# Rounding distances, first transfers and the gate and val projections of a hybrid block on eight cores

**Profiler page.** One profiled execution on the slowest core, in us unless ns is written; L12 is line 12 of the kernel. 1 busy time (PEld: TensorE's weight loads), 2 busy tenths in 40 slices (PEclk: granted clock), 3 DMA queues, 4 the chain that ended last, 5 costly groups with the idle time before them and its releaser, 6 DMA issues.

```text
span 308.9 us, 4148 instructions; the slowest of 8 cores (302.6 to 308.9 us)
## 1 busy us (share of the span) xinstructions
PE 286.6 (93%) x1544; PEld 254.5 (82%) x1544; DVE 229.4 (74%) x286; ACT 206.2 (67%) x317; POOL 0.7 (0%) x6
## 2 busy tenths in 40 slices
PE   7899984299999999999999999999999999999892
PEld 6899873199999999999999888888888888888682
DVE  1353130799998489999989796594869999989684
ACT  2162117999588998757698464528888887777353
POOL 0000000000000000000000000000000000000000
PEclk9999999578888888888888888888889999999998
DMA  7999999999995468877888797433787999999001
GB/s 168 339 329 336 335 350 333 348 338 342 333 292 208 150 262 248 295 275 275 282 276 283 270 277 243 152 122 136 272 273 247 290 327 339 345 328 290 15 0 68
DMA packets 11972, 80.24 MB, mean 260 GB/s; under 512 B 1456, under 2 KB 1584, under 8 KB 2608
## 3 DMA queue, kind: packets, MB, share of 16 engines
q1 hardware_dynamic: 11808, 79.97, 78.2%
q10 hardware_dynamic: 144, 0.01, 0.0%
HBM read 79.45 MB, written 0.52 MB: 259 GB/s over the span
## 4 chain that ended last, share of the span: by engine, by line
PE 81%; DMA 13%; DVE 3%; issue 1%; ACT 1%; SPq 0%; DVEq 0%; ACTq 0%
PE main L1076 16%; PE main L1101 16%; PE main L1071 16%; PE main L1070 16%; DMA raw<-weights 13%; PE main L1114 3%; PE main L1120 3%; PE main L1113 3%; PE turn L1126 2%; PE main L1156 1%; DVE w_lo L762 1%; PE turn L1163 1%; PE main L1136 1%; PE main L1142 1%; PE main L1137 1%
## 5 line engine op out<-in xcount | busy, mean ns | idle before, releaser
L762 DVE TENSOR_TENSOR w_lo<-raw,w_hi 128x2048 fp32r<-128x2048 f32 x56 | 127.3, 2285 | 18.9 <-ACT w_hi L500 18.9
L500 ACT ACTIVATE w_hi<-raw 128x2048 fp32r<-128x2048 f32 x56 | 106.5, 1912 | 38.4 <-DMA raw<-weights 22.7
L1101 PEld LDWEIGHTS main<-u,raw 128*128 128x128 f32 x448 | 64.4, 215 | 1.9 <-issue 0.9
L1101 PE MATMUL main<-u,raw 128*128 128x130 f32 (+1 forms) x448 | 64.9, 311 | 0.5 <-DMA raw<-weights 0.5
L1070 PE MATMUL main<-w_hi,u_hi 128*128 128x512 f32 x128 | 55.5, 434 | 2.0 <-ACT w_hi L500 2.0
L1071 PE MATMUL main<-w_hi,u_lo 128*128 128x512 f32 x128 | 53.6, 419 | 0.0
L487 ACT ACTIVATE tap_products<-glu,param 128x128 f32<-128x128 f32 x152 | 48.1, 391 | 5.0 <-PE main L1101 3.2
L1076 PE MATMUL main<-w_lo,u_hi 128*128 128x512 f32 x128 | 38.5, 428 | 9.3 <-DVE w_lo L762 9.3
L1076 PEld LDWEIGHTS main<-w_lo,u_hi 128*128 128x128 f32 x128 | 26.8, 211 | 15.8 <-DVE w_lo L762 10.1
L750 DVE SCALAR_TENSOR_TENSOR conv_b<-glu,param,conv_b 128x128 f32<-128x128 f32 x88 | 25.8, 347 | 16.1 <-ACT conv_b L481 13.1
L1070 PEld LDWEIGHTS main<-w_hi,u_hi 128*128 128x128 f32 x128 | 26.5, 207 | 7.1 <-ACT w_hi L500 2.4
(11 more groups left out here) (175 smaller groups left out, 325.5 us busy)
## 6 DMA issues: line engine op xcount, KB each, us to landing
raw<-weights SPq DMA_DIRECT2D x71, 1024.0 KB, 7.8
raw<-weights SPq DMA_DIRECT2D x2, 512.0 KB, 8.3
mem_cols<-mem_t SPq DMA_DIRECT2D x1, 1024.0 KB, 22.2
mem_rows<-mem SPq DMA_DIRECT2D x1, 1024.0 KB, 31.9
xt<-x_t SPq DMA_DIRECT2D x2, 316.0 KB, 5.7
x_res<-x_own SPq DMA_DIRECT2D x1, 512.0 KB, 9.7
final_gain<-final_g SPq DMA_DIRECT2D x1, 512.0 KB, 14.5
out<-out_rows SPq DMA_DIRECT2D x2, 256.0 KB, 2.6
```

What stands on the lines that cost most here:

```text
L500: act.activation(w_hi[:, m % HI_SLOTS, :], raw[:, n % RAW_SLOTS, :], ACT.Copy).then_inc(hi_done, 1)
L762: dve.tensor_tensor(w_lo[:, n % RAW_SLOTS, :], raw[:, n % RAW_SLOTS, :], w_hi[:, m % HI_SLOTS, :].bitcast(F32), ALU.subtract).then_inc(lo_ ...
L1101: last = pe.matmul(into[:, b, :], raw[:, c % RAW_SLOTS, cols], rows[:, at, first:WIN], start=at == 0 and b == 0, stop=at == KB - 1 and b = ...
```

**Timings so far.**

- time, median of 3 runs: 310.47 us (310.46 to 311.95)
- the profiled execution: 310.73 us, span of its slowest core 308.9 us
- TensorE busy: 286.6 us, 93% of the span
- VectorE busy: 229.4 us, 74%
- ScalarE busy: 206.2 us, 67%
- DMA: 80.24 MB, mean 260 GB/s
- granted TensorE clock in 40 slices: `9999999578888888888888888889999999998` (tenths)

**Task.**

```python
u = rmsnorm(h, norm_g[l])
proj = jnp.einsum("bsd,de->bse", u, w_in[l])          # 12 projections of 1024 columns
(b_a, c_a, xin_a, z_a, val_b, gate_b, z_b, q_x, z_x, g_a, g_b, g_x) = jnp.split(proj, SPLIT_POINTS, axis=-1)

ya = b_a * causal_dwconv(c_a * xin_a, conv_a_w[l])    # 3 taps
ya = jnp.einsum("bsc,cd->bsd", jax.nn.silu(z_a) * ya, w_out_a[l])

yb = val_b * jax.nn.sigmoid(gate_b)
yb = causal_dwconv(yb, conv_b_w[l]) + conv_b_b[l]     # 31 taps
yb = jax.nn.silu(layernorm(yb, ln_b_g[l], ln_b_b[l]))
yb = jnp.einsum("bsc,cd->bsd", jax.nn.silu(z_b) * yb, w_out_b[l])

mem_n = rmsnorm(mem, mem_norm_g[l])                   # 256 rows
yx = memory_cross_attention(q_x, mem_n, w_kv[l])      # 4 heads
yx = jnp.einsum("bsc,cd->bsd", jax.nn.silu(z_x) * yx, w_out_x[l])

merged = jax.nn.sigmoid(g_a) * ya + jax.nn.sigmoid(g_b) * yb + jax.nn.sigmoid(g_x) * yx
h = h + jnp.einsum("bsd,de->bse", merged, w_o[l])
return rmsnorm(h, final_g)
```

**Change tried.**

- Gate and val, all pairs but the first, are split like other chunks. TensorE multiplies `w_hi` by a tile that holds the high and the low parts of u side by side (2 x 158 columns, one bank for each block of 128 channels), and then `w_lo` by the high part. ScalarE copies the low columns out and VectorE adds them.
- ScalarE's distances fall from 5 to 1, 2, 3 or 4 chunks in the stages of gate, val, g_a and the keys, VectorE's from 3 to 1 or 2.
- x^T and the first weight chunk come in one transfer each instead of two halves, and the sums of squares run before the first gate pair instead of inside it.
- The transfer of memory's rows moves from behind chunk 8 to behind chunk 19, that of its columns from behind chunk 5 to behind chunk 7; memory's norm is computed later accordingly.
- The order of chunks, the convolution's steps for each chunk, the buffers and the warm-up products (12 to 17) are adapted.

```diff
--- before.py
+++ after.py
@@ -56,16 +56,15 @@
 
 
 
-CHUNK_ORDER = ([("gate", 0, 0), ("val", 0, 0)]
-               + [("gate", 0, 1), ("g_a", 0, 0), ("val", 0, 1), ("g_a", 0, 1),
-                  ("gate", 1, 0), ("g_a", 1, 0), ("val", 1, 0), ("g_a", 1, 1),
-                  ("gate", 1, 1), ("z_b", 0, 0), ("val", 1, 1), ("z_b", 0, 1)]
-               + [("k", 0, 0), ("z_b", 1, 0), ("k", 0, 1), ("z_b", 1, 1),
-                  ("k", 1, 0), ("z_a", 0, 0), ("k", 1, 1), ("z_a", 0, 1)]
-               + [("c_a", 0, 0), ("z_a", 1, 0), ("x_a", 0, 0), ("z_a", 1, 1),
-                  ("c_a", 0, 1), ("b_a", 0, 0), ("x_a", 0, 1), ("b_a", 0, 1),
-                  ("c_a", 1, 0), ("b_a", 1, 0), ("x_a", 1, 0), ("b_a", 1, 1),
-                  ("c_a", 1, 1), ("x_a", 1, 1)]
+CHUNK_ORDER = ([("gate", 0, 0), ("val", 0, 0), ("gate", 0, 1), ("val", 0, 1), ("g_a", 0, 0),
+                ("gate", 1, 0), ("g_a", 0, 1), ("val", 1, 0), ("g_a", 1, 0),
+                ("gate", 1, 1), ("g_a", 1, 1), ("val", 1, 1), ("z_b", 0, 0)]
+               + [("k", 0, 0), ("z_b", 0, 1), ("k", 0, 1), ("z_b", 1, 0),
+                  ("k", 1, 0), ("z_b", 1, 1), ("k", 1, 1), ("z_a", 0, 0)]
+               + [("c_a", 0, 0), ("z_a", 0, 1), ("x_a", 0, 0), ("z_a", 1, 0),
+                  ("c_a", 0, 1), ("z_a", 1, 1), ("x_a", 0, 1), ("b_a", 0, 0),
+                  ("c_a", 1, 0), ("b_a", 0, 1), ("x_a", 1, 0), ("b_a", 1, 0),
+                  ("c_a", 1, 1), ("b_a", 1, 1), ("x_a", 1, 1)]
                + tiles("q", "v", "z_x") + in_turns("out_a", "g_x")
                + [("g_b", 0, 0), ("g_b", 0, 1), ("g_b", 1, 0), ("out_x", 0, 0), ("g_b", 1, 1), ("out_x", 0, 1),
                   ("out_x", 1, 0), ("out_x", 1, 1)] + tiles("out_b")
@@ -74,8 +73,9 @@
 CHUNK_AT = {chunk: c for c, chunk in enumerate(CHUNK_ORDER)}
 
 
-WHOLE = ("gate", "val", "c_a", "x_a")
-SPLIT_CHUNKS = [c for c, (kind, _, _) in enumerate(CHUNK_ORDER) if kind not in WHOLE]
+WHOLE = ("c_a", "x_a")
+WHOLE_CHUNKS = [("gate", 0, 0), ("val", 0, 0)]
+SPLIT_CHUNKS = [c for c, chunk in enumerate(CHUNK_ORDER) if chunk[0] not in WHOLE and chunk not in WHOLE_CHUNKS]
 SPLIT_AT = {c: m for m, c in enumerate(SPLIT_CHUNKS)}
 
 
@@ -97,7 +97,7 @@
 PRODUCT_SLOTS = 4
 
 CONV_FROM = CHUNK_AT["val", 0, 1]
-CHUNK_STEPS = {"gate": (7, 3), "val": (7, 3), "g_a": (3, 2), "z_b": (3, 2), "k": (9, 5), "c_a": (6, 4), "x_a": (6, 4),
+CHUNK_STEPS = {"gate": (3, 1), "val": (3, 1), "g_a": (3, 2), "z_b": (3, 2), "k": (9, 5), "c_a": (7, 5), "x_a": (7, 5),
                "z_a": (3, 2), "b_a": (3, 2), "q": (3, 1), "v": (6, 3)}
 
 
@@ -110,7 +110,7 @@
     return sum(conv_steps(n)[0] for n in range(c + 1))
 
 
-WARM_UP = 12
+WARM_UP = 17
 
...
@@ -169,8 +169,9 @@
         u = sbuf("u", [P, KB, WIN], at=at)
         q_rows = sbuf("q_rows", [P, D], at=at)
         y_x_hi = sbuf("y_x_hi", [P, KB, TOK], F32R, at=at)
-        u_hi = sbuf("u_hi", [P, KB, TOK], F32R)
-        u_lo = sbuf("u_lo", [P, KB, TOK], F32R)
+        u_parts = sbuf("u_parts", [P, KB, 2 * WIN], F32R)
+        u_hi = u_parts[:, :, HALO:WIN]
+        u_lo = u_parts[:, :, WIN + HALO:2 * WIN]
         glu = sbuf("glu", [P, KB, WIN])
         conv_b = sbuf("conv_b", [P, KB, TOK])
 
...
 
-        pair_banks = {"gate": (0, 2), "val": (1, 3), "c_a": (0, 2), "x_a": (1, 3)}
+        pair_banks = {"gate": (0, 0), "val": (2, 2), "c_a": (0, 2), "x_a": (1, 3)}
 
         def one_bank(kind, n):
             return main[:, bank[kind, n], :]
@@ -276,6 +278,13 @@
 
         def two_banks(kind, n):
             return main[:, bank[kind, n]:bank[kind, n] + 2, :]
+
+        def split_pair_banks(kind, columns):
+            first = pair_banks[kind][0]
+            return main[:, first:first + PAIR, columns]
+
+        rounded_columns = slice(0, WIN)
+        low_columns = slice(WIN, 2 * WIN)
 
         def pair_bank(kind, j):
             width = WIN if kind in ("gate", "val") else WIN_A
...
 
-            def load_xt(f):
-                rows = slice(f * KB // 2, (f + 1) * KB // 2)
-                sp.dma_start(xt[:, rows, :], x_t[:, rows, :]).then_inc(xt_loaded[f], 16)
-
-            load_xt(0)
-            sp.dma_start(raw[:, 0, first_half], weights[0][:, first_half]).then_inc(first_half_loaded, 16)
-            load_xt(1)
-            sp.dma_start(raw[:, 0, second_half], weights[0][:, second_half]).then_inc(raw_loaded[0], 16)
-            for c in range(1, 4):
+            sp.dma_start(xt[:], x_t).then_inc(xt_loaded, 16)
+            for c in range(0, 3):
                 load(c)
             sp.dma_start(param[:], params).then_inc(param_loaded, 16)
-            for c in range(4, 6):
+            for c in range(3, 8):
                 load(c)
             sp.dma_start(mem_cols[:], mem_t).then_inc(mem_cols_loaded, 16)
-            for c in range(6, 9):
+            for c in range(8, 20):
                 load(c)
             sp.dma_start(mem_rows[:], mem).then_inc(mem_rows_loaded, 16)
-            for c in range(9, CHUNKS - 8):
+            for c in range(20, CHUNKS - 8):
                 load(c)
             sp.wait_ge(pv_done, 1)
             sp.dma_start(x_res[:], x_own).then_inc(resid_loaded, 16)
@@ -516,23 +516,27 @@
             act.dma_start(gains[:], norm_gains).then_inc(gain_loaded, 16)
             act.wait_ge(fills, 1)
...
-            act.activation(u_hi[:], u[:, :, HALO:WIN], ACT.Copy).then_inc(u_hi_done, 1)
-
-            def gate_pair(j):
-                past(pair_at("gate", j), 5 if j else 1)
-                if j == 0:
-                    act.wait_ge(gate_scaled, 1)
-                if j >= 2:
-                    act.wait_ge(glu_done, j - 1)
-                act.activation(gate[:, j % 2, :, :], pair_bank("gate", j) if j else gate[:, 0, :, :],
-                               ACT.Sigmoid).then_inc(gate_done, 1)
+            act.activation(u_parts[:, :, 0:WIN], u[:], ACT.Copy).then_inc(u_hi_done, 1)
+
+            def gate_pair(j, ahead):
+                past(pair_at("gate", j), ahead)
+                if j >= 1:
+                    act.wait_ge(gate_scaled, j)
+                    act.activation(gate_low[:], split_pair_banks("gate", low_columns), ACT.Copy).then_inc(gate_low_done, 1)
+                act.wait_ge(gate_scaled, j + 1)
+                act.activation(gate[:], gate[:], ACT.Sigmoid).then_inc(gate_done, 1)
+
+            def val_pair(j, ahead):
+                past(pair_at("val", j), ahead)
+                act.wait_ge(glu_done, j)
+                act.activation(val[:], split_pair_banks("val", low_columns), ACT.Copy).then_inc(val_low_done, 1)
 
...
-            gate_pair(0)
-            past(pair_at("val", 0), 2)
-            gate_pair(1)
-            row_past("g_a", 0, 0)
-            past(pair_at("val", 1), 5)
+            gate_pair(0, 1)
+            past(pair_at("val", 0), 1)
+            gate_pair(1, 1)
+            val_pair(1, 1)
+            row_past("g_a", 0, 0, 2)
+            gate_pair(2, 2)
+            row_past("g_a", 0, 1, 2)
+            gate_a_rows(0)
+            val_pair(2, 2)
+            row_past("g_a", 1, 0, 2)
             mem_round(range(KB // 2))
-            row_past("g_a", 0, 1)
-            gate_a_rows(0)
-            gate_pair(2)
+            gate_pair(3, 2)
+            row_past("g_a", 1, 1, 2)
+            gate_a_rows(1)
             mem_round(range(KB // 2, KB))
-            row_past("g_a", 1, 0)
-            past(pair_at("val", 2), 5)
+            val_pair(3, 3)
+            row_past("z_b", 0, 0, 2)
...
+            dve.wait_ge(u_done, 1)
+            low_part(u_parts[:, :, WIN:2 * WIN], u[:], u_parts[:, :, 0:WIN], u_hi_done, 1, u_lo_done)
             x_rstd_pair = x_rstd[:].unsqueeze(1).to_broadcast([P, PAIR, WIN])
             dve.wait_ge(chunk_done, pair_at("gate", 0) + 1)
-            dve.tensor_tensor(gate[:, 0, :, :], pair_bank("gate", 0), x_rstd_pair, ALU.mult).then_inc(gate_scaled, 1)
-            dve.wait_ge(u_done, 1)
-            low_part(u_lo[:], u[:, :, HALO:WIN], u_hi[:], u_hi_done, 1, u_lo_done)
-            split_to(pair_at("val", 0))
+            dve.tensor_tensor(gate[:], pair_bank("gate", 0), x_rstd_pair, ALU.mult).then_inc(gate_scaled, 1)
             dve.wait_ge(chunk_done, pair_at("val", 0) + 1)
-            dve.tensor_tensor(val_scaled[:], pair_bank("val", 0), x_rstd_pair, ALU.mult).then_inc(val_scaled_done, 1)
-            dve.wait_ge(val_scaled_done, 1)
-            dve.wait_ge(gate_done, 1)
-            dve.tensor_tensor(glu[:, 0:PAIR, :], val_scaled[:], gate[:, 0, :, :], ALU.mult).then_inc(glu_done, 1)
-
-            def glu_pair(j):
-                past(pair_at("val", j), 3)
+            dve.tensor_tensor(val[:], pair_bank("val", 0), x_rstd_pair, ALU.mult).then_inc(val_done, 1)
+
+            def glu_product(j):
+                dve.wait_ge(val_done, j + 1)
                 dve.wait_ge(gate_done, j + 1)
-                dve.tensor_tensor(glu[:, PAIR * j:PAIR * j + PAIR, :], pair_bank("val", j), gate[:, j % 2, :, :],
-                                  ALU.mult).then_inc(glu_done, 1)
```

(222 more changed lines are left out.)

73 lines of the change are left out of this document (20 added, 53 removed).

**Predicted.** VectorE was taken to set the stage up to the key products, its work reaching 63 us and the stage ending near 66 instead of 79.3. The sum 310.5 - 13 + 3 gave 300.5 us, range 293 to 308.

**Outcome.** New time over old: 0.966, so faster.

The changed kernel took 300.41 us (median of 4 runs, 299.64 to 301.19) against 310.76 us for the kernel before in the same comparison: ratio 0.966, 95% interval 0.9622 to 0.9698. The forecast was 300.5 us in a range of 293 to 308. The profiled execution took 300.08 us, with a span of 298.3 us on its slowest core against 308.9. Runs in which one die took clearly longer than the other at a lower granted clock are left out of the ratios.

A forecast was written before the change was run, and what follows sets the result against it.

The forecast's parts named there:

- The wait of 9 us that would go: Before the product at 59.86 us: the shorter distances take away the 9 us that matmuls with low parts wait.
- The key stage 13 us earlier: Stage ahead of the key products: what ended at 79.3 us would end near 66, 13 us earlier.
- VectorE then sets the stage: Ahead of the key products: VectorE's splits, taps, sums and mem_lo, from 21 us on, add up to 63 us.
- Pairs from 5.2 to 4 to 4.5 us: Last six gate and val pairs: each drops from 5.2 us (16 products in four passes) to 4 to 4.5.
- What the three passes are worth: Gate and val: shorter pairs, but six more chunks to round, 6 x 1.91 us on ScalarE, 6 x 2.29 on VectorE.
- Three microseconds given back: Later stages: some 3 us go back, through about thirteen moved tap products and gained time running at eight tenths clock.
- First transfers and memory's rows: Early weight transfers: memory's rows, moved behind chunk 19, no longer hold back weights; no separate size given.

**Why the time was forecast right, and which steps were not.**

**Main cause.** The kernel became faster because ScalarE and VectorE no longer split chunks so far ahead in the first stage, and a wait of TensorE of 9.0 us in one piece went. Before, ScalarE rounded up to five chunks ahead, and as it works in order, the convolution's first taps stood behind roundings whose chunks had not landed. VectorE waited 13.1 us for these taps: 5.6 us of it were ScalarE's waits for transfers, and 3.8 us two roundings. TensorE waited 9.0 us for a subtraction that VectorE did only behind the taps. In the changed kernel VectorE's wait is 0.7 us, and TensorE has none for a subtraction there. Shorter distances put into the kernel before, with nothing else changed, gave 0.9723 of its time (interval 0.9708 to 0.9738). Distances of 4 and 3 put back into the changed kernel gave 1.0108, where the changed kernel itself had 0.9803 in another session. Both were measured where TensorE had nearly its full clock. In the session of the result, where the gain was larger (0.966), only the two kernels ran, and their traces carry the argument. The Trainium skill, "TensorE: Matmul & The Clock Gate", section "Architectural detail: the array is 16× 32×32, not 1× 128×128", says that ScalarE's and VectorE's queues are strictly first in, first out. The traces agree: with the long distances put back, the first taps ran right behind a rounding that had waited 5.05 us.

**A cost that the forecast left out.** It counted the 9 us wait, but not the clock behind it. In the kernel before TensorE came out of the wait at a granted clock of 0.50 and kept it until 65 us. Four products and a pair then took 2.08 and 5.87 us, against 1.05 for four such products at 0.81 and 4.31 for a pair at the full clock: an estimate of 2.6 us. The 11 us at 0.81 from 68 to 79 us cost it an estimated 2.1 us more. The changed kernel had no stretch at 0.50 before its key products, but some 25 us at 0.81 (20 to 31 and 43 to 57 us), an estimate of 4.8 us lost. So the clock took nearly the same from both, and that the time came out within 0.1 us of the forecast is in part this luck.

**The wait of 9 us that would go.** Right: TensorE's waits for roundings, subtractions and weights between 20 us and the keys fell from 11.8 to 0.4 us, its idle time over the whole span from 22.3 to 10.4.

**The key stage 13 us earlier.** The forecast had the first key product, less the part of z_b that moved behind it, 13 us earlier. Right in size: the first key product moved from 79.0 to 63.2 us, and with the 3.1 us of z_b that now stand behind it, 12.7 us were gained.

**"VectorE then sets the stage".** The forecast added up VectorE's work ahead of the key products, from 21 to 63 us. This step failed for the clock that was granted, and its 63 us agreed with the trace partly by chance. At a clock of 0.81 to 1.0 (mean 0.89 from 20 to 63 us) TensorE was busy 42.6 of 43 us. Its own work fills the stretch: six pairs of 4.1 to 4.7 us and five parts of about 3 us. VectorE was close behind, with 37 us busy. At the full clock VectorE and ScalarE do set part of it: the keys started at 63.7 us with TensorE waiting 4.1 us for splits, and at 60.2 in one run with all taps taken out of the stage. That is 3.5 us for work that the forecast had counted at about 9.

**Pairs from 5.2 to 4 to 4.5 us.** Mis-sized. A split pair took 2.59 + 2.08 = 4.67 us at 0.81, and 2.31 + 1.75 = 4.06 us at the full clock. The 5.2 us were a plain pair at 0.81; at the full clock one took 4.31 us, and four of the six pairs of the kernel before had that clock. So the saving is 0.5 us at 0.81 and about 0.2 at the full clock, not 0.7 to 1.2. The second half of a split pair keeps it small: a product with 158 columns took 109 ns (1.75 us for 16), though one with 316 columns took 144. At 0.81 one with 158 columns took 130 ns, hardly less than one with 256 columns (a key product), 133. The Trainium skill, same page, section "LDWEIGHTS (loading the stationary operand)", has a load of 128 columns of weights at 128/1.2, an estimate of 107 ns, and the 109 ns are near it. That the load is the floor is argued and not shown: the trace's records of these loads last 186 to 192 ns each at the full clock and overlap, and no run changed the load alone.

**What the three passes are worth.** The forecast counted them as part of the gain. At the full clock they cost time: the changed kernel took 290.62 us and the same with plain float32 pairs 287.75, 2.9 us less. The 0.2 us that a pair saves on TensorE are outweighed by 1.91 us of ScalarE and 2.29 us of VectorE for each of six chunks: TensorE waited 4.1 us for splits of pairs ahead of the keys, and in the plain form for none. At 0.81 the trace shows no TensorE wait over 0.4 us from 20 us to the scores, and a pair is 0.5 us shorter than a plain one, so there they should pay by up to 3 us; that is argued from the trace and not shown by a run, as no later session granted 0.81.

**Three microseconds given back.** The forecast gave two reasons, thirteen tap products moved into later stages and a stretch at 0.81 that ends when it did. Right in size (3.8 us, from 14.4 us ahead at the scores to 10.6 at the end), half right in cause. It is the clock: behind the scores 60 us were granted 0.81 where it had been 32, and TensorE's busy time for the same chunks grew from 103.4 to 106.8 us with its idle time unchanged. But the stretch didn't end when it did before. The stretches at 0.81 began at 16 instead of 68 us on the cores shown, were broken by stretches of full clock, and ended at 271 instead of 230 us. Over the whole span the lost clock is nearly the same: 298.3 x (1 - 0.870) = 38.8 us after, and before 308.2 x (1 - 0.875) = 38.5 us on the same core 0, 308.9 x (1 - 0.883) = 36.1 us on core 1, the slowest. The postponed taps cost nothing here, as TensorE waited for nobody from 64 to 200 us. Moving many more does cost: in one run with all 24 products and 12 own taps of the stage moved behind it, at nearly the full clock, the kernel took 304.99 us, against 290.62 for the changed kernel in another session, with TensorE waiting 7.3, 5.4 and 5.2 us for VectorE. Of the 7.3 us, 5.2 are there in the changed kernel too at that clock.

**First transfers and memory's rows.** The forecast had memory's rows no longer hold back weights early. Nothing measurable came of it. The first two pairs ended at 20.4 us instead of 19.7, at a clock of 0.81 from 16 us on, and with plain pairs the shorter distances alone (0.9723) did as well as with the new transfers and order (0.9725 and, in another session, 0.971).

**What to carry to other kernels.**

How far ahead an in-order engine prepares operands is a cost where its input is still on the way: everything that stands behind the preparation waits for a transfer that nobody needs yet. Look for an engine with a long wait on a transfer whose result is wanted several steps later, while another engine waits for something small behind it; two chunks ahead were enough here, and a wait of 9 us went without taking any work away. The sum of such waits says little by itself: with shorter distances and plain pairs ScalarE still waited 7.3 and 11.2 us for transfers, and TensorE hardly at all. What counts is what stands behind them. And a long wait can cost more than its length, as TensorE came out of the 9 us at half its clock and lost an estimated 2.6 us more. Replacing plain float32 products by three of rounded parts pays only while the engines that make the parts are off the path, and with short products it saves little: half the columns took three quarters of the time.

**What the runs showed of the hardware.**

The same two kernels took 310.76 and 300.41 us in one session and 296.76 and 290.62 us in another. The granted clock tells them apart: a mean of 0.86 to 0.89 by core with long stretches at 0.81 in the first, 0.95 to 0.99 in the second, where the changed kernel's trace has no such stretch. The gain was 3.4% in one and 2.0% in the other. VectorE nearer the path at the full clock fits this, as the changed kernel's TensorE waited 0.4 us ahead of the keys in the first session and 4.7 in the second, but the kernel before was not traced in the second. The Trainium skill, "TensorE: Matmul & The Clock Gate", section "Seeing it yourself", advises to budget 13/16 of the clock for sustained dense matmul on all cores; the first session agrees with its 0.81, the second doesn't. The chip of the first session isn't known, so chip and session can't be told apart. Two variants should be compared in one session only, and a claim on which engine bounds a stage holds for the clock that its trace was granted.

After a wait TensorE's clock was found at 0.50, half its full speed, in three traces: behind the 9.0 us wait of the kernel before (58 to 65 us), behind the 2.9 and 5.3 us of the kernel with long distances (50 to 52 and 72 to 76 us), and behind a wait of 5.2 us in the changed kernel at the full clock, where the stretch from 156 to 160 us has 0.52.
